# LayerNorm behind a convolution: row sums and squares added by VectorE ahead of TensorE's column sums

### What is the reference?

```python
def layernorm(x, g, b):
    mu = jnp.mean(xf, axis=-1, keepdims=True)
    var = jnp.mean(jnp.square(xf - mu), axis=-1, keepdims=True)
    y = (xf - mu) * lax.rsqrt(var + LN_EPS)
    return (y * g + b)

def conformer_conv(h, w_pw1, b_pw1, w_dw, b_dw, ln_g, ln_b, w_pw2, b_pw2):
    u = h @ w_pw1 + b_pw1
    a, gate = jnp.split(u, 2, axis=-1)
    u = a * jax.nn.sigmoid(gate)
    u = lax.conv_general_dilated(u, w_dw[:, None, :], window_strides=(1,),
        padding=[(CONV_WIDTH - 1, 0)], feature_group_count=D_MODEL) + b_dw   # 31 taps
    u = jax.nn.silu(layernorm(u, ln_g, ln_b))
    return u @ w_pw2 + b_pw2
...
k = (mem_n @ w_k); v = (mem_n @ w_v)      # the memory's keys and values, both layers
```

### What does the change do?

VectorE's partial sum also takes in chunks 4 and 5. TensorE adds `acc` into MEAN before its last round of diagonals and then chunks 6 and 7, each behind its own bias add. ScalarE writes the squares of pair 0 to `sq` and those of pairs 1 to 3 to PSUM banks (the fourth pair to the banks of the second, behind their reader); VectorE adds them pair by pair onto `sq`, and TensorE sums the two chunks that are left.

```diff
@@ -81,8 +81,8 @@
 STATS = dict(pe_side=1, act_side=1, rstd_ready=1)
 MEM_ROWS = dict(act_side=3, step=3)
 MEM_TURN = dict(pe_side=2, part_hi=2, part_lo=2)
-PARTIAL_SUMS = (1, 2, 0)
-LN_CENTRED = dict(pe_side=1, step=4, squared=4)
+PARTIAL_SUMS = (1, 2, 2)
+LN_CENTRED = dict(pe_side=1, step=7, squared=4)
 LN_SUM = dict(pe_side=1, act_side=1)
 LN_SCALED = dict(rstd_ready=1, step=4, gated=4, part_hi=4, part_lo=4)
 GATES_SPLIT = dict(act_side=1, step=2)
@@ -560,6 +560,10 @@
     def column(j):
         return vec[:, j:j + 1]
 
+    def squares_at(p):
+
+        return ps[:, (UNIT_B, UNIT_C, UNIT_B)[p - 1]:(UNIT_B, UNIT_C, UNIT_B)[p - 1] + 2, :] if p else sq[:, 0:2, :]
+
     def half_rows(eo):
 
         return slice(eo * HEAD_DIM, (eo + 1) * HEAD_DIM)
@@ -1000,6 +1004,10 @@
             pe.wait_ge(part_lo, b.at("part_lo", -2 * KV["part_lo"]))
             for r in range(2 * len(ROUNDS)):
                 c, (k0, n) = r // len(ROUNDS), ROUNDS[r % len(ROUNDS)]
+                if r == 2 * len(ROUNDS) - 1:
+
+                    pe.wait_ge(step, b.at("step"))
+                    pe.matmul(ps[:, MEAN, :], ones[:, :], acc[:, :], start=True, stop=False)
 
                 pe.wait_ge(diag_hi, r + 1)
                 pe.wait_ge(diag_lo, r + 1)
@@ -1012,20 +1020,16 @@
 
         def ln_centred():
 
-            pe.wait_ge(t_ready, b.at("t_ready"))
+            for a in range(2):
+                pe.wait_ge(psum_read, b.at("psum_read", a - 1))
+                last = pe.matmul(ps[:, MEAN, :], ones[:, :], conv[:, 2 * DVE_PAIRS + a, :], start=False, stop=a == 1)
+            last.then_inc(pe_side, 1)
+
+        def ln_sum():
+
             pe.wait_ge(step, b.at("step"))
-            pe.wait_ge(psum_read, b.at("psum_read"))
-
-            first_rows = [acc[:, :]] + [conv[:, c, :] for c in range(4, DC)]
-            for n, part in enumerate(first_rows):
-                last = pe.matmul(ps[:, MEAN, :], ones[:, :], part, start=n == 0, stop=n == len(first_rows) - 1)
-            last.then_inc(pe_side, 1)
-
-        def ln_sum():
-
-            for c in range(DC):
-                pe.wait_ge(squared, b.at("squared", c // 2 - 3))
-                last = pe.matmul(ps[:, VARIANCE, :], ones[:, :], sq[:, c, :], start=c == 0, stop=c == DC - 1)
+            for a in range(2):
+                last = pe.matmul(ps[:, VARIANCE, :], ones[:, :], sq[:, a, :], start=a == 0, stop=a == 1)
             last.then_inc(pe_side, 1)
 
         def gates():
@@ -1479,7 +1483,10 @@
             for p in range(4):
 
                 act.wait_ge(step, b.at("step", p + 1))
-                act.activation(sq[:, 2 * p:2 * p + 2, :], conv[:, 2 * p:2 * p + 2, :], ACT.Square).then_inc(squared, 1)
+                if p == 3:
+
+                    act.wait_ge(step, b.at("step", 5))
+                act.activation(squares_at(p), conv[:, 2 * p:2 * p + 2, :], ACT.Square).then_inc(squared, 1)
 
         def ln_sum():
             act.wait_ge(pe_side, b.at("pe_side", 1))
@@ -1955,6 +1962,11 @@
                 c = conv[:, 2 * p:2 * p + 2, :]
                 dve.scalar_tensor_tensor(out=c, in0=mean2, scalar=-1.0 / D, in1=c, op0=ALU.mult,
                                          op1=ALU.add).then_inc(step, 1)
+            for p in range(1, 4):
+
+                dve.wait_ge(squared, b.at("squared", p + 1))
+                dve.wait_ge(step, b.at("step", p + 3))
+                dve.tensor_tensor(sq[:, 0:2, :], squares_at(p), sq[:, 0:2, :], ALU.add).then_inc(step, 1)
 
         def ln_scaled():
             dve.wait_ge(act_side, b.at("act_side"))
```

More of the change, by code:

```diff
@@ L1013, in ln_centred @@
         def ln_centred():
-            pe.wait_ge(t_ready, b.at("t_ready"))
-            pe.wait_ge(step, b.at("step"))
-            pe.wait_ge(psum_read, b.at("psum_read"))
-            first_rows = [acc[:, :]] + [conv[:, c, :] for c in range(4, DC)]
-            for n, part in enumerate(first_rows):
-                last = pe.matmul(ps[:, MEAN, :], ones[:, :], part, start=n == 0, stop=n == len(first_rows) - 1)
+            for a in range(2):
+                pe.wait_ge(psum_read, b.at("psum_read", a - 1))
+                last = pe.matmul(ps[:, MEAN, :], ones[:, :], conv[:, 2 * DVE_PAIRS + a, :], start=False, stop=a == 1)
             last.then_inc(pe_side, 1)
         def ln_sum():
-            for c in range(DC):
-                pe.wait_ge(squared, b.at("squared", c // 2 - 3))
-                last = pe.matmul(ps[:, VARIANCE, :], ones[:, :], sq[:, c, :], start=c == 0, stop=c == DC - 1)
+            pe.wait_ge(step, b.at("step"))
+            for a in range(2):
+                last = pe.matmul(ps[:, VARIANCE, :], ones[:, :], sq[:, a, :], start=a == 0, stop=a == 1)
             last.then_inc(pe_side, 1)
```

### Where does the old version spend its time?

How to read it: one execution, slowest core, us unless ns; L and a number is a source line. 1 busy time by engine, 2 the same in 40 slices (tenths; PEclk the granted TensorE clock), 3 DMA queues, 4 the chain that set the end, 5 groups by cost and what they waited for, 6 DMA issues and landing times.

```text
span 2668.9 us, 31663 instructions
## 1 busy us (share of the span) xinstructions
PE 2634.1 (99%) x12431; PEld 2183.5 (82%) x12431; DVE 1020.6 (38%) x1350; ACT 939.0 (35%) x1301; POOL 1256.8 (47%) x620
## 2 busy tenths in 40 slices
PE   8999999999999999999999999999999999999998
PEld 6887888888888788888888888888888878888887
DVE  6985434122144464341222563311114245421212
ACT  4444443222233473432222413322224246322223
POOL 3654534444444584444443444444444468444442
PEclk9999999999999999999999999999999999999999
DMA  5452513322332214132222332233333322333331
GB/s 164 127 174 64 187 50 108 98 95 95 101 97 87 80 49 166 59 99 96 95 96 93 99 99 95 87 107 95 98 95 94 95 80 69 98 97 101 95 95 56
DMA packets 171439, 262.44 MB, mean 98 GB/s; under 512 B 16418, under 2 KB 80346, under 8 KB 170282
## 3 DMA queue, kind: packets, MB, share of 16 engines
q1 hardware_dynamic: 161018, 236.34, 27.9%
q10 hardware_dynamic: 10288, 24.26, 2.6%
HBM read 254.17 MB, written 11.61 MB: 100 GB/s over the span
## 4 chain that ended last, share of the span: by engine, by line
PE 96%; DVE 1%; ACT 1%; POOL 0%; issue 0%; DMA 0%; ACTq 0%; SPq 0%; DVEq 0%
PE ps L911 84%; PE ps L1152 2%; PE ps L994 2%; PE ps L1009 2%; PE ps L1110 1%; PE ps L1135 1%; PE ps L1085 1%; PE ps L1056 1%; POOL w_lo L725 0%; PE ps L796 0%; PE ps L1072 0%; PE ps L1028 0%; DVE q_lo L1676 0%; PE ps L888 0%; PE ps L1039 0%
## 5 line engine op out<-in xcount | busy, mean ns | idle before, releaser
L725 POOL TENSOR_TENSOR w_lo<-stage,w_hi 128x1024 fp32r<-128x1024 f32 x444 | 1079.2, 2439 | 1275.8 <-ACT w_hi L1233 1275.6
L1233 ACT ACTIVATE w_hi<-stage 128x1024 fp32r<-128x1024 f32 x444 | 463.0, 1055 | 1119.9 <-PE ps L911 1088.9
L911 PE MATMUL ps<-h_hi,w_hi 128*128 128x512 f32 x1912 | 749.9, 392 | 0.0
L911 PE MATMUL ps<-h_lo,w_hi 128*128 128x512 f32 x1912 | 744.7, 390 | 0.0
L911 PE MATMUL ps<-h_hi,w_lo 128*128 128x512 f32 x1912 | 744.6, 389 | 0.0
L911 PEld LDWEIGHTS ps<-h_hi,w_hi 128*128 128x128 f32 x1912 | 359.4, 188 | 77.8 <-issue 3.6
L911 PEld LDWEIGHTS ps<-h_lo,w_hi 128*128 128x128 f32 x1912 | 359.4, 188 | 76.3 <-issue 2.4
L911 PEld LDWEIGHTS ps<-h_hi,w_lo 128*128 128x128 f32 x1912 | 359.4, 188 | 74.9
L911 PE MATMUL ps<-mid_hi,w_hi 128*128 128x512 f32 x992 | 386.0, 389 | 1.4 <-POOL w_lo L725 1.4
L911 PE MATMUL ps<-mid_hi,w_lo 128*128 128x512 f32 x992 | 385.9, 389 | 0.0
L911 PE MATMUL ps<-mid_lo,w_hi 128*128 128x512 f32 x992 | 385.9, 389 | 0.0
(11 more groups left out here) (239 smaller groups left out, 2685.4 us busy)
## 6 DMA issues: line engine op xcount, KB each, us to landing
stage<-in_ff_w SPq DMA_DIRECT2D x256, 256.0 KB, 2.9
stage<-in_ffn_w_gate SPq DMA_DIRECT2D x88, 256.0 KB, 2.8
stage<-in_ffn_w_up SPq DMA_DIRECT2D x88, 256.0 KB, 3.0
stage<-in_ffn_w_down SPq DMA_DIRECT2D x88, 256.0 KB, 2.9
stage<-in_conv_pw_w SPq DMA_DIRECT2D x48, 256.0 KB, 3.2
stage<-in_conv_w_in SPq DMA_DIRECT2D x48, 256.0 KB, 3.0
stage<-in_attn_w_qkv SPq DMA_DIRECT2D x48, 256.0 KB, 3.0
stage<-in_mem_wk SPq DMA_DIRECT2D x32, 256.0 KB, 3.0
```

What stands on the lines that cost most here:

```text
L725: pool.tensor_tensor(w_lo[:, slot], stage[:, wo_stage(b, j, after)], w_hi[:, slot].bitcast(F32), ALU.subtract).then_inc(tile_lo, 1)
L911: last = pe.matmul(ps[:, banks[n], 0:width], lhs, mov, start=k == 0 and m == 0, stop=k == 2 * tiles - 1 and m == 2)
L1233: act.activation(w_hi[:, slot], stage[:, wo_stage(b, m, after)], ACT.Copy).then_inc(tile_hi, 1)
```

### How fast was the old version?

| | before |
|---|---|
| time, median of 3 runs | 2670.77 us |
| profiled execution: time, span | 2670.74 us, 2668.9 us |
| PE (TensorE matmul) busy | 2634.1 us, 99% of the span |
| VectorE, ScalarE, GpSimd busy | 1020.6, 939.0, 1256.8 us |
| chain that ended last | PE 96%, DVE 1%, ACT 1% |
| share of lines 1009, 1028 in that chain | 2%, 0% |

### What did the forecast say?

The prediction took TensorE to bound the kernel from the last convolution matmul to the second projection; 2.1 us (mean) plus 4.84 us (variance, capped by ScalarE) made 6.9 us less, 2663.9 us, between 2662.0 and 2665.8 us.

### What happened to the run time?

The edit hardly moved the run time (-0.3%).

The changed kernel took 2661.17 us (median of 7 runs, 2659.61 to 2663.03), the kernel before 2669.88 us (7 runs, 2667.95 to 2671.12, among them the three behind the forecast's 2670.77 us): a ratio of 0.997 with a 95% interval from 0.9961 to 0.998, so 8.7 us less, with an interval of 5.3 to 10.4 us.

A forecast was written before the change was run, and what follows sets the result against it.

The forecast's parts named there:

- The main cause: From the last convolution matmul to the second projection, shorter mean and variance sums on TensorE save 6.9 us.
- ScalarE caps the variance's gain: Variance sum before the root: TensorE saves 5.2 us, but ScalarE waits only 4.84 us, so 4.84 us come through.
- VectorE's adds are hidden: Three adds of squares, about 1.2 us each, end 2 us before the value projection leaves TensorE free.
- The prediction's way to end slower: Adds and GpSimd's weight splits hold TensorE in the second value projection: about 2671.6 us; chance of slower 0.02.
- The mean's term: Mean sums around the convolution's end: about 3.5 us stand where 5.55 us stood, 2.1 us gone.
- 2670.77 us less 6.9 us: Whole kernel: baseline less the savings gives 2663.9 us, between 2662.0 and 2665.8 us, no term for unchanged parts.

### Why the direction and the mechanism were right and the time fell below the range

**The main cause, as forecast.** The path through the end of the convolution to the second projection (called the stretch here; it begins with the eighth of 14 rounds of diagonals) is shorter by 7.4 us: 60.62 us before, 53.24 us after. TensorE bounds most of this part and did the sums by `ones` between its value projections; now VectorE adds most chunks up under other work, and TensorE has six matmuls by `ones` fewer behind the squares and two fewer for the mean. Each half was run by itself: with the mean's part alone (two more partial sums on VectorE, `acc` summed ahead of the last round, each last chunk behind its bias add) the stretch fell by 2.42 us, with the squares' part alone (three adds on VectorE, two chunks left to sum) by 4.91 us, together 7.33 us. The profile was read rightly in this: both sums stood on the chain that ended last, at 4.53 and 6.88 us.

**ScalarE caps the variance's gain: right.** The prediction said that of 5.2 us saved in TensorE's variance sum only 4.84 us come through, the idle time of ScalarE before the root, because ScalarE evicts the value projection and splits a tile before it takes the root. The squares' part alone brought 4.91 us; the root stands behind the split with no idle time. With one of the two remaining variance matmuls left out, the stretch stayed at 53.26 us: TensorE saved 0.86 us and waited 0.83 us longer ahead of the second projection (2.40 instead of 1.57 us). How much a wait can give back is read from the idle time of the engine that waits, here the 4.84 us before the root, not from the work of the engine it waits for.

**VectorE's adds are hidden: right.** The three adds took 3.88 us, 1.225 us each, and ended 2.0 us before TensorE was free for the squares, as forecast. The two new partial sums took 2.14 us, inside the convolution. The prediction's way to end slower, adds and GpSimd's weight splits slowing each other until all is given back, did not come about: of the three adds only the last half microsecond lay beside a split, and the second value projection's four splits took 9.45 us after and 9.37 us before. The Trainium skill (SBUF — State Buffer, section "SBUF: two separate sides") says that a VectorE operation with two SBUF inputs and a GpSimd operation that reads SBUF lock each other out of a shared port pair. The trace agrees: the partial sums read two SBUF operands, and the GpSimd diagonal that ran beside them took 1.36 us instead of 1.04 us before, and 1.05 us with the squares' part alone, which has no such sums; the adds of squares have one operand in PSUM, and the last one, beside a weight split, took 1.225 us like the other two.

**The mean's term was too small.** The prediction put 5.55 us before against 3.5 us after, 2.1 us gone. From the first bias add to the value projection it was 235.92 - 229.84 = 6.08 us before, and 232.30 - 229.51 = 2.79 us after, with the 0.86 us moved into the convolution 3.65 us. 2.43 us are gone. The 5.55 us was not what the rows of the kernel before add up to: 1.42 us of bias adds, 0.14 us to the first sum and 4.53 us of sums make 6.09 us. With 2.43 us the sum would have been 7.3 us.

**The step that failed: 2670.77 us less 6.9 us, with a range of 1.9 us to either side.** This took three runs of the kernel before as its exact time and put what happens outside the stretch at nothing, without a reason. Of the 2.7 us by which the forecast missed, 0.9 us are the baseline, 0.5 us the stretch (7.38 instead of 6.9 us) and 1.3 us the rest by the medians (8.71 instead of 7.38 us). The kernel before came out at 2669.88 us over seven runs and at 2669.32 us over 25 later ones, with single runs from 2667.22 to 2671.01 us; from 2669.88 us the same sum and width give 2661.1 to 2664.9 us, which just holds 2661.17 us. With the stretch alone put right the range would still have ended at 2661.5 us. And 2.2 us of the 9.6 us between the first two profiles lie where nothing was changed. There, TensorE's granted clock stood at half in other places: 16 matmuls near 14 us took 5.50 us before and 3.92 us after, and eight records near the end 1.87 and 1.05 us. The Trainium skill (TensorE: Matmul & The Clock Gate, section "What's actually happening") says that the number of slow matmuls at a kernel's start varies from run to run. The profiles here agree only in part: the time of those 16 matmuls varied between kernels that are alike up to there, but two profiles of the changed kernel showed 3.92 and 3.91 us.

**What stays open.** The medians differ by 8.7 and 8.4 us, the stretch by 7.4 us. The interval of 5.3 to 10.4 us holds 7.4 us, so the remaining 1.0 to 1.3 us need no cause of their own. With the mean's part alone the median fell by 4.5 us, 2.0 us more than its stretch gave, but its interval of 1.3 to 6.4 us holds 2.42 us as well. Whether the places of half clock go with a kernel or with the execution is not shown. The two profiles of the changed kernel speak for the kernel; the runs with the squares' part alone speak for the execution: four at a mean granted clock of 0.996 took 2660.84 to 2661.99 us, the other six, at 0.993 to 0.995, 2663.31 to 2665.76 us. The time of the 16 matmuls near 14 us alone does not explain the 1.2 us ahead of the stretch, either: with the mean's part alone they took 5.43 us, and the stretch still began 1.6 us earlier than before.

### What carries over to other kernels?

When an engine at 99% does small reductions between its big matmuls, look for an engine that idles there: adding chunks on VectorE ahead of a matmul by ones cost nothing here, since the adds ended 2.0 us before the big matmuls did. Take the gain from the idle time of whoever waits for the sum, for the work ahead of that wait in its own list caps it: here 4.84 of 5.2 us. A forecast of 0.3% needs a baseline of more than three runs and a range that holds the unchanged part's own spread, here 3.8 us between the fastest and the slowest of 25 runs.

### What did the runs show of the hardware that was not expected?

TensorE's granted clock fell to half in places that differ between kernels of the same code up to there: 16 matmuls took 3.91 to 3.92 us in three profiles and 5.43 to 5.51 us in the other three. One such place does not tell which kernel is ahead: where the 16 took 5.43 us, the 24 small records ahead of them had taken 2.79 us, against 5.31 us where the 16 took 3.92 us. Two profiles of the same kernel, from separate sets of runs, agreed within 0.05 us at the start of the second projection (257.39 and 257.44 us) and within 0.1 us in the span (2659.3 and 2659.2 us), while single runs of that kernel spread over 3.5 us (2659.61 to 2663.12 us). So an agreement of two profiles says little about the spread of the runs.
